# Splitting the transfers of the expert weights between the DMA queues of SyncE and ScalarE

## The diff under test

SyncE keeps the loads of experts 2 and 3 of every pass. From pass 2 on, those of experts 0 and 1 are issued by ScalarE on its own queue, in its program after the last copy for that expert and a wait for the expert's down product.

```diff
+            def load_expert(i, j):
+
+                e = act.snap((i % NG) * GROUP + j)
+                act.dma_start(E_W[f"all{j}"], experts_in[bass.ds(e, 1), :, :].rearrange("a p w -> p (a w)")).then_inc(
+                    sem(f"gu_loaded{j}"), 16)
+
-            def group_pass(i, first=False):
+            def group_pass(i, first=False, loads=False):
...
                     ac(X["actT"], psum[:, GU_BANK[j % 2], 256:384], ACT.Copy).then_inc(sem("e_actT"), 1)
+                    if loads and j < 2:
+                        act.wait_ge(sem("down"), q + 3)
+                        load_expert(i + 1, j)
...
-            with act.Fori(1, last_pass + 1) as i:
-                group_pass(i)
+            with act.Fori(1, last_pass) as i:
+                group_pass(i, loads=True)
+            group_pass(last_pass)
...
             with sp.Fori(2, last_pass) as i:
-                for j in range(GROUP):
+                for j in (2, 3):
                     load_expert(i, j)
-            for j in range(GROUP - 1):
-                load_expert(last_pass, j)
+            load_expert(last_pass, 2)
             sp.wait_ge(sem("down"), last_pass * GROUP + 3)
```

## The computation

```python
def run_block(args):
    tok, e = args
    xb = t_pad[tok]
    hb = jax.nn.silu(xb @ w_gate[e]) * (xb @ w_up[e])   # 1024 -> 512, twice
    return hb @ w_down[e]                               # 512 -> 1024
...
yb = lax.map(run_block, (buf_tok.reshape(n_blocks, MOE_BLOCK), block_e))
y = jax.ops.segment_sum(yb.reshape(cap, d) * buf_w[:, None], buf_tok, num_segments=n + 1)
...
x = x + hier_moe(h, ...)
return rmsnorm_2(x, final_norm_w)
```

## Baseline

| | before |
|---|---|
| time, median | 1604.44 us |
| profiled execution: own time, span | 1605.6 us, 1603.8 us |
| PE busy | 1292.5 us (81%) |
| DVE busy | 611.2 us (38%) |
| ACT busy | 474.3 us (30%) |
| chain that ended last, share of transfers of expert weights | 39% |
| transfers of 6144 KB (6.29 MB) | 55, median 45.3 us from issue to landing |
| matmuls of gate and up (L991), idle before them | 222.7 us, of which 222.2 us ended by transfers |

### Profiler output for the unedited kernel

One profiled execution on the slowest core, in us unless ns is written; L12 is line 12 of the kernel. 1 busy time (PEld: TensorE's weight loads), 2 busy tenths in 40 slices (PEclk: granted clock), 3 DMA queues, 4 the chain that ended last, 5 costly groups with the idle time before them and its releaser, 6 DMA issues.

```text
span 1603.8 us, 32016 instructions
## 1 busy us (share of the span) xinstructions
PE 1292.5 (81%) x14154; PEld 1012.0 (63%) x14154; DVE 611.2 (38%) x986; ACT 474.3 (30%) x767; POOL 0.2 (0%) x4
## 2 busy tenths in 40 slices
PE   9999999999999999998666576575675666657656
PEld 9999999999999999985433333342342333333333
DVE  6967657777977786731101010010010110110001
ACT  6855575566544464521000000000000000000001
POOL 0000000000000000000000000000000000000000
PEclk9999999999999999999888888798797887888879
DMA  8442234454566654799999999999999999999996
GB/s 337 158 155 86 104 132 153 169 178 172 183 240 237 250 179 178 310 339 429 437 434 435 435 432 432 432 432 432 433 432 434 434 433 434 434 435 435 432 431 267
DMA packets 30318, 518.01 MB, mean 323 GB/s; under 512 B 3488, under 2 KB 3616, under 8 KB 5920
## 3 DMA queue, kind: packets, MB, share of 16 engines
q1 hardware_dynamic: 30096, 516.71, 78.4%
q10 hardware_dynamic: 144, 0.17, 0.0%
HBM read 515.81 MB, written 1.05 MB: 322 GB/s over the span
## 4 chain that ended last, share of the span: by engine, by line
PE 53%; DMA 39%; DVE 5%; ACT 2%; issue 1%; SPq 0%; DVEq 0%; ACTq 0%
DMA e_all<-experts 39%; PE psum L359 11%; PE psum L360 11%; PE psum L361 11%; PE psum L991 7%; PE psum L1039 4%; PE psum L1047 2%; DVE w_low L1692 1%; PE psum L595 1%; PE psum L1021 1%; DVE x_yb L2367 1%; ACT x_actT L1605 1%; DVE a_gdn_qk L1741 1%; DMA w_raw<-dense 1%; PE psum L968 0%
## 5 line engine op out<-in xcount | busy, mean ns | idle before, releaser
L991 PE MATMUL psum<-e_all,x_xt 128*32 128x256 f32 x4096 | 292.9, 449 | 222.7 <-DMA e_all<-experts 222.2
L991 PEld LDWEIGHTS psum<-e_all,x_xt 128*32 128x32 f32 x4096 | 144.0, 129 | 361.4 <-DMA e_all<-experts 239.0
L359 PE MATMUL psum<-h_high,w_high 128*128 128x256 f32 x864 | 245.9, 285 | 0.6 <-DVE w_low L1692 0.5
L360 PE MATMUL psum<-h_low,w_high 128*128 128x256 f32 x864 | 242.7, 281 | 0.0
L361 PE MATMUL psum<-h_high,w_low 128*128 128x256 f32 x864 | 242.6, 281 | 0.0
L1692 DVE TENSOR_TENSOR w_low<-w_raw,w_high 128x2048 fp32r<-128x2048 f32 x99 | 226.0, 2289 | 27.9 <-ACT w_high L1131 21.1
L1131 ACT ACTIVATE w_high<-w_raw 128x2048 fp32r<-128x2048 f32 x99 | 189.2, 1914 | 59.7 <-PE psum L361 50.4
L2367 DVE COPY x_yb<-psum 128x256 f32<-128x256 f32 x64 | 27.2, 425 | 429.0 <-PE psum L1039 429.0
L359 PEld LDWEIGHTS psum<-h_high,w_high 128*128 128x128 f32 x864 | 162.7, 188 | 7.6 <-issue 3.8
L360 PEld LDWEIGHTS psum<-h_low,w_high 128*128 128x128 f32 x864 | 162.8, 188 | 0.1
L361 PEld LDWEIGHTS psum<-h_high,w_low 128*128 128x128 f32 x864 | 162.8, 188 | 0.0
(11 more groups left out here) (466 smaller groups left out, 1917.4 us busy)
## 6 DMA issues: line engine op xcount, KB each, us to landing
e_all<-experts SPq DMA_DIRECT2D x55, 6144.0 KB, 45.3
w_raw<-dense SPq DMA_DIRECT2D x100, 1024.0 KB, 4.8
e_all<-experts SPq DMA_DIRECT2D x10, 2048.0 KB, 25.2
e_all<-experts SPq DMA_DIRECT2D x17, 1024.0 KB, 7.0
e_all<-experts SPq DMA_DIRECT2D x2, 4096.0 KB, 20.7
e_all<-experts SPq DMA_DIRECT2D x2, 1536.0 KB, 7.6
e_all<-experts SPq DMA_DIRECT2D x1, 2560.0 KB, 9.0
all_c_late<-c SPq DMA_DIRECT2D x1, 2048.0 KB, 19.6
```

Of the source, the lines that this page charges most:

```text
L359: mm(ps, w[0], src[0], start=start, stop=False, **kw)
L360: mm(ps, w[0], src[1], start=False, stop=False, **kw)
L991: last = mm(half(psum[32 * s:32 * s + 32, GU_BANK[j % 2], 0:256], P), X["xt"][:, k, CAP * j:CAP * (j + 1)], expert_gu(j, k)[:, :, s * P:(s ...
```

## A guess before measuring

The prediction took transfers to bound the expert stage, the DMA engines fully busy at 434 GB/s. To 1604.5 us it added 12 us at the tail and 1 to 2 us in the middle, about 1618; it forecast 1617 us, range 1604 to 1627.

## Measured

Change in run time: +1.8%.

The kernel with the change takes 1632.65 us (median of 5 runs, 1629.62 to 1636.48) against 1604.44 us (1604.10 to 1605.10): a ratio of 1.0179, 95% interval 1.0168 to 1.0189, so 28 us slower. The profiled executions have spans of 1603.8 us before and 1630.9 us after, 27.1 us apart.

The account below looks back on a forecast made before the run.

Parts of the forecast that it names:

- A second queue adds no bandwidth: Expert stage: the DMA engines are already fully busy at 434 GB/s, so another queue moves no more data.
- ScalarE's new waits fit into its idle time: Expert stage: ScalarE works only 6.52 of 100 us, so waiting for down products costs nothing.
- The two queues share the engines evenly: Expert stage: experts 0 and 1 run beside 2 and 3; expert 1 lands only 8 to 14 us before expert 3.
- moves the tail by 12 to 18 us: Kernel's end: expert 1 lands at 1572 to 1578 us instead of 1560.04, delaying TensorE's last 34.8 us of work.
- engines that served loads in the order of issue: Strongest rival: expert 1 lands where it did, time stays at 1604.5 us; chance of within 0.2%: 0.17.
- the middle of the stage keeps its length: Middle of the expert stage: a pass stays at 58 us, with 1 to 2 us in all for an empty queue.
- the kinder side: Last pass: expert 1 lands about together with expert 2, not some 13 us after it; the tail moves 12 us.
- The sum 12 + 1.5 us: Whole kernel: 12 us of later tail plus 1 to 2 us of empty-queue moments, giving about 1618 us.

## Looking back

### Why the prediction failed

The main cause of the 28 us is which experts share the transfer engines. With experts 0 and 1 on one queue and 2 and 3 on the other, expert 1, which used to land 14.5 us after expert 0 and 14.5 us before expert 2, landed together with expert 2 or up to 10.7 us behind it in every pass but the first that was split. This costs twice. In the last pass it moves the start of the final 34 us of TensorE work: 13.1 us. And in most passes it keeps expert 0's buffer, which is freed only behind expert 1's gate and up, locked until all outstanding loads have landed or nearly so. The engines then pause, for up to 3.9 us a pass: 424 GB/s instead of 433 from 800 to 1500 us, and an end of the transfers 15.0 us later. With the pairs changed, experts 0 and 2 against 1 and 3, on the same two queues, the kernel took 1608.9 us.

- "A second queue adds no bandwidth": right. The Trainium skill says so in "DMA: Bandwidth & Descriptors", section "Issuing engines are not separate DMA queues": transfers from all issuers run on the same 16 engines and interleave. The traces agree: 433 GB/s from 800 to 1500 us with one queue, and 433 GB/s with two queues when TensorE finished expert 0 before expert 1.
- "ScalarE's new waits fit into its idle time": right. With all four loads of a pass issued by ScalarE on its one queue the kernel took 1605.7 us, a ratio of 1.0007.
- The two queues share the engines evenly, so that expert 1 lands late, and this moves the tail by 12 to 18 us: right as far as the runs show, and 13.1 us in size. With only the last pass split the kernel took 1617.1 us, 12.3 us more, with the transfers ending when they did before. By the Trainium skill, "DMA: Bandwidth & Descriptors", section "Queues, rings and completion order", an engine takes packets in turn from the queues that have work; the late landing of expert 1 fits that, and engines that served loads in the order of issue would have left it at 1560 us.
- The step that failed is "the middle of the stage keeps its length; I allow 1 to 2 us in all for moments in which one queue is empty". The mechanism was named, and its size was wrong: it was 15.0 us. The prediction had both figures of the margin, expert 0 released about 8 us after expert 1 has landed, and expert 3, the last load outstanding, landing 8 to 14 us after expert 1, but did not hold them against each other. At the handover at 880 us expert 1's landing and expert 0's next issue are 9.0 us apart (gate and up took 5.77 us there, after 25.4 us of waiting, at a granted clock of 0.54 over the first 5 us, near the lower of its two levels), and expert 3 lands 9.1 us after expert 1, at 889.4 us. Two things open the gap further: the engines are at 0 GB/s from 888 us, over 1 us ahead of that landing, and they stay there until 890 us, 0.7 us past the issue at 889.27 us. In the later passes expert 3 landed 10.9 to 18.2 us after expert 1, and the pauses were 0 to 2.2 us. A margin of about zero that recurs in 14 passes was taken for a small loss; it was one of about 1 us a pass. When TensorE finished expert 0 before it waited for expert 1, the pauses went, and 18.2 us of the time, about 4 of them by less work left behind expert 1.
- Expert 1 about together with expert 2 in one pass and some 13 us behind it in the next, the last pass on the kinder side: the alternation showed, but weaker. Read load by load, expert 1 landed 10.7, 1.4, 5.0, 1.4, 5.8, 2.0, 4.5, -0.2, 7.3 and 1.1 us behind expert 2 in ten passes one after the other, and then 2.7, 4.9 and, in the last pass, -0.1 us (1588.2 and 1588.3 us). The kinder side was right for the last pass. Why the swing is smaller than by hand no run shows.
- The sum 12 + 1.5 us gave 1618 us and 1617 us as the forecast; with 15.0 us in place of 1.5 it is about 1631 us, where 1632.65 us was measured. The range ended at 1627 us.

### What to carry to other kernels

When transfers bound a stage and the consumer takes them in a fixed order, a second queue may bring no bandwidth, as here, and still change the order of landing: ask for each load which others it now shares the engines with, and put loads that are needed one after the other on the same queue in that order, or at least don't let the one needed first share with those needed last (experts 0 and 2 against 1 and 3 still cost 4.5 us here). Then ask at the moment of the latest landing how many loads are still outstanding until the next buffer comes free; where that margin is near zero, count a pause in every round. Freeing a buffer before the wait for the next one restored the full rate here, though it gained nothing with a single queue.

### What the runs showed that was not expected

- The kernels with the pauses were less repeatable: 1629.62 to 1636.48 us in the change and 1610.47 to 1624.63 us with the loads of the last pass alone put back on one queue, against 1.3 us of spread in the two-queue kernel in which TensorE finished expert 0 first (1614.01 to 1615.28, 4 runs). But with all loads issued by ScalarE on one queue the time scattered too, from 1604.01 to 1609.94 us, so the pauses are not shown to be the cause.
- The kernel before was limited at its end by two things at once, TensorE's 34.8 us of work behind expert 1 and the landing of expert 2, which came at 1574.6 us, only 1 us before TensorE took it up: finishing expert 0 earlier, which takes about 4 us of that work away, saved nothing (ratio 1.0007, 0.9998 to 1.0017).
